# Router on raw x, first and last expert items written out, splits running ahead across items, and a new end

### What does this kernel compute?

```python
def modulate(h, shift, scale):
    return h * (1.0 + scale[:, None, :]) + shift[:, None, :]

def moe_swiglu(h, router_w, router_b, w_gate, w_up, w_down):
    logits = (h @ router_w).astype(jnp.float32) + router_b.astype(jnp.float32)
    top_v, top_i = lax.top_k(logits, TOP_K)                     # 2 of 8
    wts = jax.nn.softmax(top_v, axis=-1)
    combine = jnp.sum(jax.nn.one_hot(top_i, N_EXPERTS, dtype=jnp.float32) * wts[..., None], axis=-2)
    out = jnp.zeros_like(h)
    for e in range(N_EXPERTS):                                  # 1024 -> 3584 -> 1024
        out = out + combine[..., e:e + 1] * swiglu(h, w_gate[e], w_up[e], w_down[e])
    return out

# second layer, and the end
x = x + gt1[:, None, :] * token_mixer(...)
h = modulate(rmsnorm(x, norm_ffn_w[layer]), sh2, sc2)
x = x + gt2[:, None, :] * moe_swiglu(h, ...)
return rmsnorm(x, final_norm_w)
```

### What does the change do?

- The router's weights take in the norm's weight and the modulation's scale (`w_rt`), its bias takes in the shift (`rb2`); raw x is turned as its quarters are done, and the reciprocal norm is applied to the logits. The permutation of item 0 carries it as well.
- `upper`, slots and other constants are made during the first layer's channel mixer.
- The item is a function, written out for the first and the last item, with the loop over those between. ScalarE and VectorE run two units ahead, across items too; the first two are split ahead of the router's end.
- Softmax weights, overfull experts and further columns lie in the first item; the sum of the earlier items in the last.
- The last result is weighted in two halves from PSUM, the combine adds straight onto `xs`, square sums are taken by halves.

```diff
-            norm(3, e_tmp, [(mix_s, 4 * L - 1 + tb) for tb in range(TB)])
+            split(0, 0)
...
+            for tb in range(TB):
+                act.wait_ge(raw_ps, tb + 1)
+                act.copy(e_tmp[:, 0:4, tb * P:(tb + 1) * P],
+                         ps[4 + tb][:].rearrange("p (k t) -> p k t", k=4)).then_inc(rawa_s, 1)
...
+            for tb in range(TB):
+                act.activation(e_xn[:, tb, :], xs[:, tb, :], ACT.Identity,
+                               scale=stat[:, 4 + tb:5 + tb]).then_inc(xn3_s, 1)
...
+            act.wait_ge(ga_s, 1)
+            act.copy(xg_hi[:, 0:4, :], e_xf[:, 0:4, :]).then_inc(xgh0_s, 1)
             act.wait_ge(ga_s, 2)
-            act.copy(xg_hi[:], e_xf[:]).then_inc(xgh_s, 1)
+            act.copy(xg_hi[:, 4:8, :], e_xf[:, 4:8, :]).then_inc(xgh_s, 1)
...
-            with act.Fori(0, n_items) as i:
-                split(0)
-                split(1)
-                copy_y(i)
+            def item(i, first=False, last=False):
+                if not first:
+                    copy_y(i)
                 for p, (kind, fc, half) in enumerate(moe_units):
-                    if p + 2 < MU:
-                        split(p + 2)
+                    if p + 2 < MU or not last:
+                        split(i, p + 2)
...
-            warm(20, 5)
-            turn_x(3, e_xn)
-            for ko in range(KO):
-                ins = pe.matmul(ps[2][0:E, 0:T], w_router[:, ko, :], e_tmp[:, ko, :], start=ko == 0, stop=ko == KO - 1)
+            for n in range(4):
+                cc, tb = divmod(n, TB)
+                pe.wait_ge(mix_s, 4 * L - 3 + n)
+                for k in range(4):
+                    ko = 4 * cc + k
+                    ins = pe.transpose(bank[:, k * P:(k + 1) * P], xs[:, tb, ko * P:(ko + 1) * P], ident[:])
+                ins.then_inc(raw_ps, 1)
...
+                    ins = pe.matmul(ps[2][:, tb * E:(tb + 1) * E], e_tmp[:, ko, tokens(tb)], w_rt[:, ko, :],
+                                    start=ko == 0, stop=ko == KO - 1)
...
+                        ins = pe.matmul(ps[4 - piece][:, k * P:(k + 1) * P], xs[:, tb, ko * P:(ko + 1) * P],
+                                        e_pw[:, tb, :], start=tb == 0, stop=tb == TB - 1)
...
-            warm(40, 2)
-            with pe.Fori(0, n_items) as i:
+            item(0, first=True)
+            with pe.Fori(1, end) as i:
+                item(i)
+            item(end, last=True)
...
+                if l == L - 1:
+                    gate_diag(4, l, 5, e_xf[:])
+                    dve.tensor_tensor(w_rt[:], w_router[:], wide(wsc[:], [P, KO, E], 2), ALU.mult)
+                    dve.tensor_tensor(w_rs[:], w_router[:], wide(adac[:, l, 3 * KO:4 * KO], [P, KO, E], 2),
+                                      ALU.mult).then_inc(fold_s, 1)
+                    low(0, 0)
...
+            for tb in range(TB):
+                ins = dve.tensor_scalar(e_pw[:, tb, :], slots[:], slot_of[:, tb, 0:1], stat[:, 4 + tb:5 + tb],
+                                        ALU.is_equal, ALU.mult)
+            low(0, 1)
...
+                    if first:
+                        if at == ("u", 0, 0):
+                            first_perm()
+                        if at == ("g", 1, 0):
+                            expert_weights()
+                        if at == ("u", 2, 0):
+                            overfull()
+                        if at == ("d", 1, 1):
+                            further_experts()
+                        if at in (("g", 3, 1), ("u", 3, 0), ("d", 2, 0)):
+                            further_columns({"g": 0, "u": 1, "d": 2}[kind])
...
+                    if last and kind in "gu" and half == 0 and 2 < fc:
+                        n = 2 * (fc - 3) + (kind == "u")
+                        earlier_items(n // 4, n % 4)
...
+            for hf in range(2):
+                cs = slice(hf * 512, (hf + 1) * 512)
+                dve.tensor_tensor(e_y[:, cs], ps[6 + hf][:], e_gt[:, cs], ALU.mult).then_inc(yw_s, 1)
+            for hf in range(2):
+                for tb in range(TB):
+                    dve.tensor_tensor(xs[:, tb, cs], xs[:, tb, cs], ps[2 * hf + tb][:], ALU.add).then_inc(xf_s, 1)
+                    ins = dve.tensor_tensor(e_acc[:, tb, cs], xs[:, tb, cs], fw_row[:, cs], ALU.mult)
...
+                dve.tensor_scalar(e_acc[:, tb, :], e_acc[:, tb, :], stat[:, 4 + tb:5 + tb], None,
+                                  ALU.mult).then_inc(out_s, 1)
```

More of the change, by code:

```diff
@@ L121, in build_program @@
             b, n_ffn = (2 - n_ffn) % NS_FFN, n_ffn + 1
+        elif k == ("mix", L - 1, 1, 1):
+            b, last_in[2] = 2, split_keys.index(("wa", L - 1, 1))
         else:
@@ L635, in _ @@
             pool.wait_ge(consts, 3)
+            for t in (slot_of, wt_of, next_of):
+                pool.memset(t[:], 0.0)
+            pool.memset(tok_c[:], 1.0)
+            link(pool.memset(upper[:], 1.0))
+            pool.affine_select(out=upper[:], in_=upper[:], compare_op=ALU.is_ge, fill=0.0, base=-1,
+                               pattern=[[1, P]], channel_multiplier=-1).then_inc(upper_s, 1)
+            pool.wait_ge(consts, 3)
             pool.wait_ge(rope_s, 1)
@@ L657, in _, with fetch, store @@
                                e_acc[:]).then_inc(yr_out, 16)
[L658 to L661, removed]
+            pool.wait_ge(xn3_s, TB)
             pool.dma_start(h_rows.rearrange("(b p) d -> p b d", p=P), e_xn[:]).then_inc(h_out, 16)
             pool.wait_ge(h_out, 16)
[L664 to L669, removed]
+            def fetch(item):
+                pool.wait_ge(ix_s, item + 1)
+                pool.tensor_tensor(spent[:, 1:2], eps_c[:], one_c[:], ALU.add).then_inc(pg_s, 1)
+                pool.indirect_dma_start(e_xn[:, 0, :], None, h_rows,
+                                        bass.IndirectOffsetOnAxis(ap=g_idx[:], axis=0)).then_inc(xr_in, 16)
+            def store(done):
+                pool.wait_ge(y_c, 2 * done)
+                pool.wait_ge(sx_s, done)
                 pool.tensor_tensor(spent[:, 0:1], eps_c[:], one_c[:], ALU.add).then_inc(pg_s, 1)
@@ L672, in _ @@
                                         e_y[:], None).then_inc(yr_out, 16)
[L673 to L678, removed]
+            fetch(1)
+            pool.wait_ge(route_s, 1)
+            end = pool.value_load(meta[0:1, 4:5], min_val=E - 1, max_val=E + 2)
+            with pool.Fori(1, end) as i:
+                store(i)
+                fetch(i + 1)
+            store(end)
+            pool.wait_ge(ga_ps, 2 * end + 2)
+            pool.wait_ge(yr_out, 16 * end + 32)
             pool.tensor_tensor(spent[:, 2:3], eps_c[:], one_c[:], ALU.add)
@@ L953, in _ @@
                         act.copy(h_hi[f % 2][:].rearrange("p a b -> p (a b)"), ps[4][:]).then_inc(mhh_s, 1)
-                    if (kind, fc, half) == ("d", FC - 2, 1):
+                    if (kind, fc, half) == ("d", FC - 2, 1) and not last:
                         act.wait_ge(ga_s, 2 * i + 4)
@@ L957, in _ @@
                         act.copy(xg_hi[:], e_xf[:]).then_inc(xgh_s, 1)
-            copy_y(n_items)
-            norm(4, e_tmp, [(xf_s, TB + tb + 1) for tb in range(TB)])
+            item(0, first=True)
+            act.wait_ge(route_s, 1)
+            end = act.value_load(meta[0:1, 4:5], min_val=E - 1, max_val=E + 2)
+            with act.Fori(1, end) as i:
+                item(i)
+            item(end, last=True)
+            act.activation(stat[:, 15:16], one_c[:], ACT.Sqrt)
+            for half in range(2):
+                for tb in range(TB):
+                    act.wait_ge(xf_s, TB + 2 * half + tb + 1)
+                    if half or tb:
+                        act.wait_ge(sq3_s, 4 + 2 * half + tb)
+                    squares(4, tb, half, 0 if half else 6, sq3_s)
+                    if half:
+                        act.wait_ge(b3_s, 2)
+                        act.wait_ge(sq3_s, 7 + tb)
+                        root(tb, rstd3_s)
         @block.tensor
@@ L1451, in _ @@
             pe.matmul(ps[5][:, 2 * E:3 * E], ones[:], sel[1], start=False, stop=True).then_inc(pos_ps, 1)
-            def gather(piece, done, bank=5):
-                if done is not None:
-                    pe.wait_ge(ga_s, done)
+            warm(6, 7)
+            pe.wait_ge(p_s, 1)
+            for piece in range(2):
                 for k in range(4):
@@ L1476, in turn_rows, with item @@
                 ins.then_inc(ga_ps, 1)
[L1478 to L1482, removed]
-            warm(40, 2)
-            pe.wait_ge(route_s, 1)
-            n_items = pe.value_load(meta[0:1, 0:1], min_val=E, max_val=E + 3)
-            with pe.Fori(0, n_items) as i:
+            def item(i, first=False, last=False):
                 for p, (kind, fc, half) in enumerate(moe_units):
-                    b = p % NS_MOE
+                    b = MOE_BUF[p % NS_MOE]
                     pe.wait_ge(taken, MU * i + (U0 + p + 1))
@@ L1491, in _ @@
                         if p == 0:
```

(177 more changed lines are left out.)

234 lines of the change are left out of this document (124 added, 110 removed).

### What does the profiler show before the change?

One profiled execution on the slowest core, in us unless ns is written; L12 is line 12 of the kernel. 1 busy time (PEld: TensorE's weight loads), 2 busy tenths in 40 slices (PEclk: granted clock), 3 DMA queues, 4 the chain that ended last, 5 costly groups with the idle time before them and its releaser, 6 DMA issues.

```text
span 1907.6 us, 26421 instructions
## 1 busy us (share of the span) xinstructions
PE 1810.6 (95%) x10046; PEld 1529.4 (80%) x10046; DVE 1507.7 (79%) x1467; ACT 1076.2 (56%) x908; POOL 89.6 (5%) x138
## 2 busy tenths in 40 slices
PE   6998989999999989988999999999999999999996
PEld 6878887899997879885787887878878778787785
DVE  5768758877766576367888888889888889889898
ACT  2453233433334462243777777777777777777774
POOL 4010000000000000001000001000000000000100
PEclk9999999999999999999999999999999999999998
DMA  8525636888863413143999999999999999999994
GB/s 301 188 89 193 191 125 213 279 301 288 308 225 107 155 45 110 46 157 113 372 358 360 381 355 364 376 353 382 363 355 378 350 382 352 372 367 361 367 367 168
DMA packets 261721, 520.81 MB, mean 273 GB/s; under 512 B 12202, under 2 KB 75924, under 8 KB 261652
## 3 DMA queue, kind: packets, MB, share of 16 engines
q1 hardware_dynamic: 257988, 506.21, 75.3%
q0 software_dynamic: 3664, 13.63, 1.8%
HBM read 511.42 MB, written 8.39 MB: 272 GB/s over the span
## 4 chain that ended last, share of the span: by engine, by line
PE 77%; DVE 14%; ACT 5%; issue 3%; DMA 1%; SPq 0%; ACTq 0%; DVEq 0%
PE bank L967 17%; PE bank L969 17%; PE bank L968 17%; PE bank L973 5%; PE bank L975 5%; PE bank L974 5%; DVE w_lo L1572 2%; DVE ada_acc L1590 2%; DVE w_lo L2102 2%; ACT w_hi L936 2%; PE bank L1520 1%; ACT w_hi L700 1%; PE bank L988 1%; PE bank L1271 1%; DMA xs<-in_x_dram 1%
## 5 line engine op out<-in xcount | busy, mean ns | idle before, releaser
L2102 DVE TENSOR_TENSOR w_lo<-ring,w_hi 128x2048 fp32r<-128x2048 f32 x336 | 768.2, 2291 | 117.3 <-ACT w_hi L936 114.2
L936 ACT CAST w_hi<-ring 128x2048 fp32r<-128x2048 f32 x336 | 640.5, 1911 | 130.0 <-PE bank L969 129.9
L967 PE MATMUL bank<-w_hi,xg_hi 128*128 128x512 f32 x896 | 358.8, 400 | 14.9 <-DVE w_lo L2102 14.9
L968 PE MATMUL bank<-w_lo,xg_hi 128*128 128x512 f32 x896 | 353.6, 395 | 0.0
L969 PE MATMUL bank<-w_hi,xg_lo 128*128 128x512 f32 x896 | 353.6, 395 | 0.0
L1572 DVE TENSOR_TENSOR w_lo<-ring,w_hi 128x2048 fp32r<-128x2048 f32 x96 | 219.7, 2291 | 102.8 <-ACT w_hi L700 102.4
L973 PE MATMUL bank<-hT_hi,w_hi 128*128 128x256 f32 x912 | 266.5, 292 | 12.2 <-DVE w_lo L1572 8.1
L974 PE MATMUL bank<-hT_lo,w_hi 128*128 128x256 f32 x912 | 259.3, 284 | 0.0
L975 PE MATMUL bank<-hT_hi,w_lo 128*128 128x256 f32 x912 | 259.2, 284 | 0.0
L700 ACT CAST w_hi<-ring 128x2048 fp32r<-128x2048 f32 x96 | 182.4, 1903 | 82.4 <-PE bank L969 45.7
L967 PEld LDWEIGHTS bank<-w_hi,xg_hi 128*128 128x128 f32 x896 | 168.6, 188 | 59.6 <-issue 13.3
(11 more groups left out here) (399 smaller groups left out, 2206.1 us busy)
## 6 DMA issues: line engine op xcount, KB each, us to landing
ring<-in_moe_w_gate_dram SPq DMA_DIRECT2D x112, 1024.0 KB, 7.2
ring<-in_moe_w_up_dram SPq DMA_DIRECT2D x112, 1024.0 KB, 7.3
ring<-in_moe_w_down_dram SPq DMA_DIRECT2D x112, 1024.0 KB, 7.5
ring<-in_ada_w_dram SPq DMA_DIRECT2D x48, 1024.0 KB, 5.5
ring<-in_w_in_dram SPq DMA_DIRECT2D x38, 1024.0 KB, 5.2
ring<-in_ffn_w_gate_dram SPq DMA_DIRECT2D x14, 1024.0 KB, 7.1
ring<-in_ffn_w_up_dram SPq DMA_DIRECT2D x14, 1024.0 KB, 5.1
ring<-in_ffn_w_down_dram SPq DMA_DIRECT2D x14, 1024.0 KB, 6.6
```

Source lines behind the costliest of these rows:

```text
L936: act.copy(w_hi[p % NS_MOE][:], ring[:, p % RING, :]).then_inc(hi_ready, 1)
L967: pe.matmul(o, xh, wh, start=start, stop=False)
L968: pe.matmul(o, xh, wl, start=False, stop=False)
L2102: dve.tensor_tensor(w_lo[p % NS_MOE][:], ring[:, p % RING, :], f32(w_hi[p % NS_MOE][:]), ALU.subtract).then_inc(taken, 1)
```

### What were the times without the change?

| | before |
|---|---|
| median of 3 runs | 1908.17 us (1906.5 to 1909.87) |
| the profiled execution: time, and its span | 1909.36 us, 1907.6 us |
| TensorE busy, span | 95% |
| VectorE, ScalarE busy | 79%, 56% |
| mean granted TensorE clock | 0.986 |
| HBM traffic | 520 MB, 272 GB/s over the span |
| 1100 to 1200 us: TensorE, VectorE, ScalarE busy | 98.55, 89.10, 73.97 us |
| 880 to 900 us: the same | 15.54, 15.53, 10.05 us |
| 1890 to 1900 us (10 us): the same | 5.20, 9.83, 1.18 us |

### Faster or slower?

Run time went down by 1.4%.

| | before | after |
|---|---|---|
| median | 1908.14 us (4 runs) | 1880.45 us (1878.08 to 1880.96, 4 runs) |
| ratio | | 0.9855, 95% interval 0.9843 to 0.9868 |
| span of the profiled execution | 1907.6 us | 1879.2 us |
| TensorE, VectorE, ScalarE busy | 95, 79, 56% | 96, 80, 56% |

The kernel is 27.7 us faster. Five marks that both traces have show where: A, the end of the last residual add of the token mixer; B, the start of the first expert matmul; C, D and E, the start of the last turning (four transposes) of `e_h`, the product of an item's gate and up parts, in items 0, 6 and 7; then the end of the span.

A forecast was written before the change was run, and what follows sets the result against it. The prediction took TensorE to bound the expert stage, with the change acting ahead of it, on its item boundaries and behind it. Sum: 22 - 2 + 9 + 8 = 37 us off 1908.2, so 1871 us; range 1861 to 1885.

The forecast's parts named there:

- Ahead of the first item: Last residual add to first expert matmul, 34.4 us: router on raw x, bookkeeping moved, two units split early; saves 22 us.
- What was said to stay: Of that 34.4 us stretch, 12 us: about 7 turning, logits, maxima; half the gather; 0.5 slot maps; 1.4 eviction; 1.2 halves.
- The first item: First expert item: takes over some 50 small VectorE operations and its third unit's split comes late; gives back 2 us.
- Boundaries: Between expert items: splitting ahead across items takes most of 10.7 us of TensorE's waits for low parts; saves 9 us.
- The end: Last matmul to scaled output, 16.8 us: earlier items' sum moved, combine's input half ready, square sums halved; saves 8 us.
- The other side: First and last items overload VectorE, three item copies bring ten more code waits, 42 us: about 1913 us; chance slower 0.04.
- Waits for code: Three copies of the item leave engines waiting for code: a wait like that of 4.23 us ten times more, 42 us.

### Why the total held and the steps behind it did not

The prediction was 1871 us, from 37 us saved: 22 ahead of the first item, 2 given back in it, 9 at the item boundaries and 8 at the end. The time was 1880.45 us, 27.7 us less than before and inside the range of 1861 to 1885. The main cause of the gain is threefold: the stretch between the last residual add and the first expert matmul fell from 34.4 to 19.3 us, sixteen loads of ScalarE's function tables left the loop over the items, which, done alone in the old kernel, is worth 14.3 us (11.9 in the trace from the last residual add on), and the new end is 8.1 us shorter. Against that stand 3.2 us in the first item and some 2.1 in the last.

**Ahead of the first item: 22 us forecast, 15.1 measured.** Right mechanism, wrong size: this is the step that made the total miss. What was said to stay, 12 us, is 19.3. Turning x, the logits and both maxima take 10.1 us and not 7. The logits are 32 products of 8 columns that took 5.31 us, for more than half of that time at half clock; with the norm put ahead of the turning and a warm-up before it they took 3.71 us at full clock. The way from the maxima to the slot maps was put at half a microsecond; it takes 3.5, because the products that count slots lie in it. For 1.2 us they wait in TensorE's order until the products for the gate's row (the factors of the last residual add; 3.61 us) and warm-up products are through, they take 1.2 themselves, and VectorE needs 1.1 behind them. With the gate's row moved ahead, in a single run, they did not queue, but ran at half clock for 2.3 us, and the way took 3.5 us again. Warm-up products behind the gather add 0.8. As for what brought the 15.1: with the bookkeeping ahead of the first item again and the first two units split only behind the gathered rows, the stretch takes 32.1 us, so these two are worth 12.9. With the bookkeeping alone put back it takes 22.6, so it is worth 3.3 where the early splits stand; the early splits alone were not put back. What is left for turning raw x and all else in the stretch is 34.4 - 32.1 = 2.3 us. Putting the norm back ahead of the turning of x cost 1.6, in a run whose logits had the full clock.

**The first item: 2 us forecast, 3.2 measured.** The cause holds, the size is 1.2 us short. TensorE waits 2.9 us, four times, for VectorE's `e_h` (the product of gate and up parts) in that item; with the bookkeeping back ahead of it, 0.3 us, once. The 3.2 are a net figure: the old kernel's first item began at about half clock (0.63 and 0.52 in the windows 900 to 902 and 902 to 904 us), behind a wait of 4.23 us, and the new one's at full clock.

**Boundaries: 9 us forecast, 10.2 measured in the six items of the loop, and the mechanism was wrong.** The prediction took the waits for low parts (14.9 us, 16 times, 10.7 without the one ahead of the first item) as the price of splitting too late and let the splits across items remove them. Nothing in the order of work stood behind that: in the traces of both kernels ScalarE rounds the gathered rows, then the next item's first two units, then copies `e_y`. With the splits across items taken out of the changed kernel this order and the time stayed: 1879.3 us, and an item of 121.6 us (123.3 before). Two waits per item were two table loads per item. In the old kernel the last function ahead of the loop is an Exp and the last inside it a Silu, and each pass loaded twice, at its head and ahead of its first Silu. A load of 1.28 us on ScalarE delays the high part, that delays the low part, and TensorE stands. With the first item written out, a Silu comes last ahead of the loop as well, and the loads are gone. One Silu of a single column ahead of the old loop does the same: 1893.7 us, an item of 121.5 us. That the loads follow from entry and exit is read from these two cases; how the compiler decides was not looked at.

The Trainium skill, "ScalarE: Activation LUTs", section "What ACT_TABLE_LOAD costs", gives about 1283 ns for the load and some 1380 ns of drain for each switch. The traces agree on the first (mean 1283 ns) and not on the second: in the old kernel the load at 1142.87 us began when the cast ahead of it ended, and the next cast began 1.30 us later.

**The last item** was left out of the sum, without a reason. At 123.7 us it takes 2.1 us more than an item of the loop: it holds the sum of the earlier items on VectorE, and TensorE waits 2.5 us for `e_h`, four times. That the one brings the other is argued; no run took the sum out. It eats what the lost table loads give in that item, and is about a quarter of what the new end brings.

**The end: 8 us forecast, 8.1 measured.** It holds, by the traces before and after: the combine no longer waits 3.1 us, and from its start to the scaled output it takes 8.5 us and not 13.7. No run put the old end back.

**The other side**, about 1913 us through a VectorE that can't absorb the work and engines that wait for code, did not come. Of its first half 5.5 us are real, the waits for `e_h` in the first and the last item. Waits for code like the one of 4.23 us ten times over did not come: TensorE's longest wait in the items is 1.1 us.

Had the saving ahead of the items been put at 15, the same sum would have given 1908.2 - 30 = 1878 us. That the boundaries' term came out right is luck: the loads lay where its waits were, and another part of the change removed them.

### What carries over to other kernels?

Before moving work to cure a wait that repeats in a loop, list everything the delaying engine does in the gap; a table load at the head of each pass is invisible in the source, and here it went away with one dummy activation ahead of the loop. Before pricing a new order, lay the old and the new order of each engine side by side: here they were the same. When a serial stretch is re-timed, walk it instruction by instruction: five pairs of tiny products that were left out of the forecast cost 2.4 us, half for themselves and half for their place in TensorE's order. A part of a change can be worth little while another part stands: the bookkeeping 3.3 us alone, both 12.9.

### What did the runs show of the hardware?

TensorE's granted clock fell to 1.2 GHz (0.50 in the windows) while it was busy without a gap. In the changed kernel it did so between 870 and 872 us, behind transposes and products of 8 columns, and stayed there until about 878 us, through four float32 products of 512 columns. In the single run with those wide products moved between the logits it fell 2 to 4 us after the last residual add, before they began, and came back only 19 us after it, though they ran in between. With eight wide bfloat16 products ahead of the transposes, and two gaps of 0.6 and 0.4 us in TensorE's work behind them, it fell only behind the logits, 9 to 11 us after that add. Whether the products or the gaps put the fall off was not separated; what makes the clock fall stays open.

The code upstream of the last residual add, nearly the same in all kernels here, ended between 861.7 and 867.6 us in eight profiles, which is more than three of the six experiments moved. In the old kernel and the same with one more Silu far behind that mark, where the code upstream is the same, it ended at 866.1 and 861.9. A mark in the trace at which the kernels part is a better zero than the start.
